# Routing and group norm inside the output projections, modulation inside the first in projection, one more expert piece fetched ahead

## The diff under test

Four things are changed together. In the first layer the modulation stage goes: its row sums and turns become steps between products of the in projection, which begins with four terms of each of four jobs; the transfers are ordered for that. In both layers of the second block RMS norm, router and routing stages go. The router multiplies the raw residual with a router matrix scaled by norm gain and modulation, round by round beside the out projection; the root of each token and the shift's part are put in afterwards, and gain and shift reach the gathered tokens when they are copied. The rest of the routing is a `tail` of the projection's stage. In the odd layer group norm and gate become steps between the first products, the projection begins with the attention half, and the refill moves to the projection's stage. Each layer fetches one more expert piece ahead (8 and 10).

```diff
-PREFETCHED = ((6, 7), (6, 7, 8, 9))
+PREFETCHED = ((6, 7, 8), (6, 7, 8, 9, 10))
...
+    def keep_busy(self, bank, n):
+        for i in range(n):
+            self.nc.tensor.matmul(self.ps[:, bank, 0:384], self.ident, self.base_consts[:, 0:384], start=i == 0, stop=i == n - 1)
...
+FIRST_PIECES = (0, 2, 1, 3)
+class FirstModulations:
+    def load(self, sp):
+        K, d = self.K, self.K.dram
+        K.load(sp, 0)
+        for seg, name in ((X, "x"), (C, "ctx")):
+            sp.dma_start(K.XT[:, :, seg], d[name].rearrange("(k p) t -> p k t", p=P)).then_inc(*K.inc("moved_aside", 16))
+        for i in (1, 4, 2, 3, 5):
+            K.load(sp, i)
+        K.issued = RING
...
+    def first_half(self, pe):
+        self.sum_rows(pe, 0)
+        self.turn(pe, 0)
+        self.sum_rows(pe, 1)
+        self.turn(pe, 1)
...
+    def steps(self):
+        return [((0, 0), self.first_half), ((2, 0), lambda pe: self.sum_rows(pe, 2)), ((3, 0), lambda pe: self.turn(pe, 2)),
+                ((3, 0), lambda pe: self.sum_rows(pe, 3)), ((3, 3), lambda pe: self.turn(pe, 3))]
...
+class GroupNorm:
...
+    def add_squares(self, pe):
+        K = self.K
+        pe.wait_ge(*K.at("squares", 4))
...
+    def spread(self, pe, b):
+        K = self.K
+        if b < 2:
+            pe.wait_ge(*K.at("inverted", 1))
+        else:
+            pe.wait_ge(*K.at("scaled", b - 1))
...
+    def steps(self):
+        mean = lambda b: lambda pe: self.add_means(pe, b)
+        spread = lambda b: lambda pe: self.spread(pe, b)
+        return [((0, 0), mean(0)), ((0, 0), mean(1)), ((1, 0), mean(2)), ((1, 0), mean(3)), ((2, 2), self.add_squares),
+                ((3, 3), spread(0)), ((4, 1), spread(1)), ((4, 3), spread(2)), ((5, 1), spread(3))]
+    def follow(self, job):
+        return job | dict(needs=lambda n: self.K.at("gated", n - 3), needed_from=4)
+def out_and_routing_stage(K, routing, ahead, group):
...
+        jobs = [feature_job(K, fb // 4, fb % 4 * P, P, K.HT[:, :, X], None, evac=gated_add_of(K, 2, fb, 0), only="dve", order=LATE_HEADS)
+                for fb in range(KD)]
+        jobs[0] = group.follow(jobs[0])
+        beside |= dict(before=group.beside(), steps=group.steps() + beside["steps"], early=(SUMS, 4))
+    gemm_stage(K, 2, jobs, "out_projection", ahead=ahead, banks=SUMS, tail=routing, **beside)
...
+                           8: ((hf[:, 0:2048], sub(hf[:, 0:2048], 0)), (hf[:, 2048:4096], sub(hf[:, 2048:4096], 2)))}
...
+                           10: ((HT[:, :, X], lambda k, c: HT[:, 4 * k + c.start // T, X]), (None, self.scattered(K)))}
...
+class Routing:
+    def beside(self):
+        last = len(self.rounds) - 1
+        at = lambda i: 2 * i + 3
+        steps = [((1, 4), self.sum_shift), ((2, 4), self.turn_shift)]
+        steps += [((at(i), 4), lambda pe, i=i: self.take_round(pe, i)) for i in range(last)]
...
+    def take_round(self, pe, i):
+        K, (s, r) = self.K, self.rounds[i]
+        pe.wait_ge(*K.at("dve_evacuated", 2 * i + 2))
...
+            pe.wait_ge(*K.at("h_kept", i))
+        for k in (2 * r, 2 * r + 1):
+            for t in (2 * s, 2 * s + 1):
+                last = K.nc.tensor.matmul(K.ps[32 * t:32 * t + NE, SUMS, 0:P], self.scaled[:, s, k, :], self.tokens(k, t),
+                                          start=k == 0, stop=k == KD - 1)
+        last.then_inc(*K.inc("logits_done"))
+        for t in (0, 1):
+            for k in (0, 1):
+                at = (2 * t + k) * P
+                last = K.nc.tensor.transpose(K.ps[:, SPREAD, at:at + P], self.tokens(2 * r + k, 2 * s + t), K.ident)
+        last.then_inc(*K.inc("h_transposed"))
...
+    def pe(self, pe):
+        K = self.K
+        self.take_round(pe, len(self.rounds) - 1)
+        pe.wait_ge(*K.at("logits_kept", 1))
+        K.nc.tensor.transpose(K.ps[:, 5, 0:P], self.rows, K.ident).then_inc(*K.inc("logits_turned"))
+        K.keep_busy(0, 8)
+        pe.wait_ge(*K.at("affinities", 1))
+        for t in range(2):
+            last = K.nc.tensor.transpose(K.ps[:, 4, t * P:(t + 1) * P], self.aff[:, t, :], K.ident)
+        last.then_inc(*K.inc("affinities_turned"))
+        K.keep_busy(0, 7)
+        pe.wait_ge(*K.at("masked", 1))
...
+        K.keep_busy(0, 2)
+    def sp(self, sp):
+        K = self.K
+        if self.n_seg == 2:
+            self.b.load_piece(K, sp, 8)
+        else:
+            self.b.load_piece(K, sp, 10)
+            sp.wait_ge(*K.at("sums_done", 1))
+            self.b.load_rest(K, sp, 10)
...
-    y = rwkv(K, m)
...
     buffers = ExpertBuffers(K, 1)
+    rwkv(K, m)
+    first = K.issued
+    K.issued += RING
     def ahead(sp):
         buffers.load_router(K, sp)
-        for i in (6, 8, 9):
+        for i in range(first, first + RING):
+            if i % RING not in m.idle_slots:
+                K.load(sp, i)
+        for i in (6, 8, 7):
             buffers.load_piece(K, sp, i)
-    out_proj_stage(K, 2, 1, ahead=ahead)
-    experts(K, buffers)
+        sp.wait_ge(*K.at("gated", 4))
+        buffers.load_piece(K, sp, 9)
+    experts(K, buffers, ahead, GroupNorm(K, m, buffers.B[:, 1860:1988]))
```

More of the change, by code:

```diff
@@ L295, in gemm_stage @@
 def gemm_stage(K, npieces, jobs, name="gemm", feed=None, also=(), before=None, ahead=None, banks=NBANK, steps=(), act_at=(), dve_at=(),
-               late=None, early=(0, 0)):
+               late=None, tail=None, early=(0, 0)):
     nc, first = K.nc, K.cursor
@@ L335, in _ @@
                 K.end_moves(sp, late[1])
+            if tail:
+                sp.wait_ge(*K.at("products_done", len(jobs)))
+                tail.sp(sp)
         @block.tensor
@@ L385, in _ @@
                 last.then_inc(*K.inc("products_done"))
+            if tail:
+                tail.pe(pe)
         @block.scalar
@@ L397, in _ @@
                     job["evac"]("act", bank_of(job, j), act).then_inc(*K.inc("act_evacuated"))
+            if tail:
+                tail.act(act)
         @block.vector
@@ L413, in _ @@
                     job["evac"]("dve", bank_of(job, j), dve).then_inc(*K.inc("dve_evacuated"))
+            if tail:
+                tail.dve(dve)
         @block.gpsimd
@@ L417, in _ @@
                 before["pool"](pool)
+            if tail:
+                tail.pool(pool)
     K.cursor += npieces
@@ L533, in filled @@
     return jobs if state is None else (jobs, (done, free))
[L536 to L597, removed]
@@ new lines, with __init__, reload, sum_rows @@
+FIRST_PIECES = (0, 2, 1, 3)
+class FirstModulations:
+    def __init__(self, K, rows):
+        self.K, self.first = K, K.cursor
+        self.rows = rows.rearrange("p (n c) -> p n c", n=EARLY)
+        self.bias = K.col("b_mod0", 0, 48)
+    def load(self, sp):
[6 more added lines that the diff above has]
+        K.issued = RING
+    def reload(self, sp):
+        K = self.K
+        for i in range(EARLY):
+            sp.wait_ge(*K.at("rows_done", i + 1))
+            K.load_next(sp)
+    def sum_rows(self, pe, i):
+        K, nc = self.K, self.K.nc
+        pe.wait_ge(*K.landed(self.first + i))
+        w = K.slot(self.first + i)
+        for k in range(KD):
+            for j in range(4):
+                last = nc.tensor.matmul(K.ps[32 * j:32 * j + 32, SUMS, i * P:(i + 1) * P], K.sil[:, 0, k, :],
+                                        w[:, k, j * P:(j + 1) * P], start=k == 0, stop=k == KD - 1)
+        last.then_inc(*K.inc("rows_done"))
+    def turn(self, pe, i):
+        K = self.K
+        pe.wait_ge(*K.at("rows_kept", i + 1))
+        if i:
+            pe.wait_ge(*K.at("columns_kept", i))
+        K.nc.tensor.transpose(K.ps[:, SPREAD, i * P:(i + 1) * P], self.rows[:, i, :], K.ident).then_inc(*K.inc("columns_done"))
+    def keep_rows(self, act, i):
+        K = self.K
+        act.wait_ge(*K.at("rows_done", i + 1))
+        K.nc.scalar.activation(self.rows[:, i, :], K.ps[:, SUMS, i * P:(i + 1) * P], ACT.Copy).then_inc(*K.inc("rows_kept"))
+    def keep_columns(self, dve, i):
+        K = self.K
+        dve.wait_ge(*K.at("columns_done", i + 1))
+        piece = FIRST_PIECES[i]
+        got = K.ps[:, SPREAD, i * P:(i + 1) * P].rearrange("p (j r) -> p r j", r=32)
+        at = slice(4 * piece, 4 * piece + 4)
+        for seg in range(2):
+            last = K.nc.vector.scalar_tensor_tensor(out=K.modcols[:, 0, seg, at], in0=got[:, seg, :], scalar=float(piece // 2),
+                                                    in1=self.bias[:, at], op0=ALU.add, op1=ALU.add)
+        last.then_inc(*K.inc("columns_kept"))
+    def modulate_chunk(self, side, k):
+        K = self.K
+        for s in range(2):
+            out, x, sh, sc = K.HT[:, k, SEGS[s]], K.XT[:, k, SEGS[s]], mod(K, 0, s, k), mod(K, 1, s, k)
+            if side == "act":
+                last = K.nc.scalar.activation(out, x, ACT.Identity, bias=sh, scale=sc)
+            else:
+                last = K.nc.vector.tensor_scalar(out, x, sc, sh, ALU.mult, ALU.add)
+        last.then_inc(*K.inc(("even_modulated", "odd_modulated")[k % 2]))
+    def first_half(self, pe):
```

(186 more changed lines are left out.)

288 lines of the change are left out of this document (176 added, 112 removed).

## The computation

```python
px = modulate(x, sh1, sc1) @ w_in[l]              # first block: x*(1+scale)+shift, then the in projection
...
y = head_group_norm(y_lat[0] + y_lat[1], gn_g, gn_b) * lat[6]      # second block, odd layer: 8 heads of 64, then the gate
y = jnp.concatenate([y_rw, y_na], -1) @ w_out                      # recurrence half and attention half
...
x = x + g1 * y
h = rms_norm_2(x, norm2_g[i]) * (1.0 + sc2) + sh2
x = x + g2 * expert_choice_ffn(h, router, w1, w3, w2)              # even layer: the context tokens too
...
aff = softmax(h @ router)                          # 16 experts
gate, idx = top_k(swapaxes(aff, 1, 2), 32)         # every expert takes 32 tokens
hid = silu(xs @ w1) * (xs @ w3)                    # xs = h[idx]; three 1024x1024 matrices for each expert
ys = (hid @ w2) * gate                             # added back at idx
```

## Where the time went without the edit

| what | us |
|---|---|
| median of three runs (lowest, highest) | 3064.14 (3063.98, 3066.82) |
| the profiled execution, its span | 3064.72, 3062.6 |
| TensorE busy in the span | 2651.3 (87%) |
| VectorE busy | 1337.9 (44%) |
| ScalarE busy | 481.5 (16%) |
| packets of the main DMA queue, share of 16 engines | 52.4% |

### One profiled run, no edit

How to read it: one execution, slowest core, us unless ns; L and a number is a source line. 1 busy time by engine, 2 the same in 40 slices (tenths; PEclk the granted TensorE clock), 3 DMA queues, 4 the chain that set the end, 5 groups by cost and what they waited for, 6 DMA issues and landing times. The chain is left out here.

```text
span 3062.6 us, 45060 instructions
## 1 busy us (share of the span) xinstructions
PE 2651.3 (87%) x19762; PEld 1652.2 (54%) x19762; DVE 1337.9 (44%) x2508; ACT 481.5 (16%) x1165; POOL 26.4 (1%) x48
## 2 busy tenths in 40 slices
PE   6989999999998999988979989889978797765655
PEld 3457844446767888735743333345458686432323
DVE  1875488533473876686321111131476763100001
ACT  1023200000212000235221010020050402100000
POOL 0000000000000000000000000000000000000000
PEclk8999999999999999998989999989889898888888
DMA  8530255332341676120259999961110026799998
GB/s 340 205 138 10 98 196 220 143 159 110 110 193 70 261 285 239 63 88 15 102 201 427 428 428 427 428 273 32 43 36 29 2 86 250 314 427 427 428 427 353
DMA packets 66466, 651.34 MB, mean 213 GB/s; under 512 B 14816, under 2 KB 25696, under 8 KB 26592
## 3 DMA queue, kind: packets, MB, share of 16 engines
q1 hardware_dynamic: 66272, 648.47, 52.4%
HBM read 644.12 MB, written 4.33 MB: 212 GB/s over the span
## 5 line engine op out<-in xcount | busy, mean ns | idle before, releaser
L367 PE MATMUL ps<-HT,ring 128*128 128x256 f32 (+1 forms) x3152 | 906.0, 447 | 24.7 <-DMA ring<-in_w_in 10.9
L367 PEld LDWEIGHTS ps<-HT,ring 128*128 128x128 f32 x3152 | 596.0, 191 | 306.1 <-issue 237.4
L2176 PE MATMUL ps<-ring,arena 128*32 128x256 f32 (+1 forms) x2976 | 370.9, 501 | 110.0 <-DMA ring<-in_moe_w 105.6
L460 DVE SCALAR_TENSOR_TENSOR acc<-ring,sil,acc 128x512 f32<-128x512 f32 x616 | 411.8, 745 | 0.0
L367 PE MATMUL ps<-arena,ring 128*128 128x256 f32 (+3 forms) x1232 | 372.7, 463 | 3.4 <-PEq L661 2.2
L2176 PEld LDWEIGHTS ps<-ring,arena 128*32 128x32 f32 (+1 forms) x2976 | 139.8, 129 | 316.9 <-issue 196.1
L367 PEld LDWEIGHTS ps<-arena,ring 128*128 128x128 f32 (+2 forms) x1232 | 229.8, 188 | 138.6 <-issue 118.6
L980 DVE SCALAR_TENSOR_TENSOR XT<-ps,modcols,XT 128x256 f32<-128x256 f32 x132 | 59.6, 481 | 296.2 <-PE ps L367 166.7
L2197 PE MATMUL ps<-ring,arena 128*32 128x256 f32 x960 | 82.4, 503 | 65.9 <-DMA ring<-in_moe_w 65.9
L2197 PE MATMUL ps<-ring,conv 128*64 128x512 f32 x512 | 115.8, 596 | 26.8 <-DMA ring<-in_moe_w 26.1
L367 PE MATMUL ps<-ring,HT 128*128 128x512 f32 (+1 forms) x288 | 105.1, 522 | 0.0
(11 more groups left out here) (390 smaller groups left out, 2575.8 us busy)
## 6 DMA issues: line engine op xcount, KB each, us to landing
ring<-in_moe_w SPq DMA_DIRECT2D x186, 2048.0 KB, 25.6
ring<-in_w_mod SPq DMA_DIRECT2D x24, 2048.0 KB, 8.2
ring<-in_ada_w SPq DMA_DIRECT2D x24, 2048.0 KB, 8.1
ring<-in_w_up SPq DMA_DIRECT2D x16, 2048.0 KB, 12.1
ring<-in_w_down SPq DMA_DIRECT2D x16, 2048.0 KB, 12.4
ring<-in_w_in SPq DMA_DIRECT2D x10, 2048.0 KB, 10.4
ring<-in_od_w_in SPq DMA_DIRECT2D x6, 2048.0 KB, 25.8
arena<-in_moe_w SPq DMA_DIRECT2D x10, 1024.0 KB, 7.9
```

The source lines that it names most:

```text
L367: last = nc.tensor.matmul(bank_of(job, j), lhsT, rhs, start=n == 0, stop=n == len(terms) - 1)
L460: ins = nc.vector.scalar_tensor_tensor(out=acc, in0=weights[:, k, :], scalar=s, in1=acc, op0=ALU.mult, op1=ALU.add)
L2176: last = nc.tensor.matmul(K.ps[M * j:M * j + M, 2 * (e % 2) + i, 0:FW], xs[:, e // 4 % 2, e % 4, 4 * h + k, :], weights((m, e, h), k, slic ...
```

## A guess before measuring

Both expert loops were taken as bound by their weights (1.01 of the DMA engines at 427 GB/s), so an earlier start ends them earlier. The terms 8 + 6 + 20 = 34 us off 3064.14 gave 3030 us, range 3017 to 3045.

## Measured

The edit saved 1.4% of the run time.

The changed kernel took 3021.09 us (median; 3019.66 to 3028.37) against 3065.19 us before, a ratio of 0.9861 with a 95% interval of 0.9843 to 0.9878: 44 us less. Measured once more without any alteration it took 3024.99 us against 3058.97 us, a ratio of 0.9882 (0.9865 to 0.9900): 34 us less. Over both measurements the medians are 3023.5 us (8 runs) and 3061.6 us (18 runs, with those beside the experiments), 38 us apart. The two profiled executions, 3064.72 us before and 3028.37 us after, differ by 36 us, and that can be followed in the rows.

What follows compares the result with a forecast made beforehand.

Steps and rivals of the forecast that it cites:

- Term of the odd layer: Recurrence's end through the odd expert loop: gather near 2601 us, 14 us, plus 1 faster gather, 4.9 extra piece: 20 us.
- the tail behind it: Odd layer, between the projection with group norm and routing products inside and the gather: 20 us.
- Term of the even layer: Even out projection and expert loop: norm and stage boundaries go, loop starts perhaps 4 us earlier; counted as 6 us.
- the extra piece: Even expert loop: worth little, since three pieces outside the ring free no slot and the queue idles meanwhile.
- Term of the start: First in projection: begins at about 29 us, not 41.66; some 6 us of row sums between products; about 8 us gain.
- The way to a slower kernel: Both projections: TensorE, in program order, stalls on VectorE's norm and routing chains; loops start later, about 3075 us; slower 0.04.

## Review

### Why the prediction came true, and where its sum was off

The forecast was 3030 us (3017 to 3045), made of 8 us at the start, 6 us in the even layer and 20 us in the odd one. Measured were 3021 and 3025 us, 34 to 44 us less than before; the rows of the two traces give 36 us. That the sum came so near is in part luck: the odd layer gave 4 us more than forecast and the start 2 us less, and the even layer's term came out by another split than the forecast's.

- **The main cause is that the odd layer's expert loop starts earlier.** From the recurrence's end to the gather, the first products of the expert stage, pass 58.4 us instead of 76.6, and the loop, bound by its weights (427 GB/s, 1.01 of the DMA engines before and after), ends as much earlier. With group norm and gate alone put back as stages, the stretch took 65.0 us and the kernel 3034.3 us. So 6.6 of the 18.2 us come from the hidden group norm. Another 5.2 us had gone already in that run, with the norm still a stage: the refill was no stage of its own (1.7 us), and the norm took 8.9 and not 12.4 us, at a granted clock of 0.95 and not 0.55. The remaining 6.5 us are the routing's, by difference of that run with the old kernel: the tail is 13.3 us shorter, the projection 6.8 us longer.
- **Term of the odd layer: 20 forecast, 24.0 by the rows.** The projection with norm and routing inside was put at 40 us and took 40.4. The step that was off is the tail behind it, put at 20 us: it took 15.6. Its serial chain, from the turn of the router's rows to the gather, is about as long as it was, 13.7 us against 14.3. But between the projection's end and that turn 1.9 us are left, where norm, router and their stage boundaries had taken 14.6. The turn, before and after:

```profile
2600.53 0.48 PE L2042 MATMUL ps<-base_consts,arena 128*128 128x128 f32 x1 [0.76 <-DVE arena L2049]
```

```profile
2570.91 0.33 PE L2216 MATMUL ps<-base_consts,arena 128*128 128x128 f32 x1
```

The granted clock is not the reason: without the products that only keep TensorE busy it was 0.65 in this tail, with them 1.00, and the tail took 15.5 and 15.6 us. The loop itself was 5.2 us shorter than before; without the two extra pieces it was 4.3 us longer again, where 4.9 were forecast for its piece.
- **Term of the even layer: 6 forecast, 6.4 by the rows, by another split.** The loop was to start 4 us earlier, and the extra piece was to add little. The first expert product came 7.5 us earlier (5.7 us up to the gather, 1.8 behind it); 1.1 us were lost up to the recurrence's end, in a stretch that scatters by some 6 us between traces. That the extra piece is worth little there was right for the reason given: without both extra pieces the even loop took 471.4 us, with them 471.3, and a stretch of the queue fell from 0.97 to 0.53 busy while no slot of the ring was freed.
- **Term of the start: 8 forecast, 6.7 us at the first modulation rows, 5.6 at the even out projection.** The projection began at 29.7 us where about 29 was forecast. The slip is in the sum: a start at 29 and not 41.7 us, less some 6 us of row sums between the products, leaves 6.7 us and not 8, and 6.7 were measured. With the old start alone put back, the first modulation rows came 6.3 us later and the even out projection 4.3 us later; the kernel took 3027.5 us, which by itself is not clear of the unaltered kernel's times.
- **The way to a slower kernel**, TensorE stalling in program order on VectorE's chains, did not come about: in both projections the waits on VectorE are under 0.8 us each. It was near, though. With the router's rounds moved behind the projection, everything else kept, the even layer needed 93.3 us from projection to gather, more than the 89.1 us of the old chain, and the kernel took 3032.8 us (3025.0 us unaltered in the same set). About 2 of the 9.8 us that this layer lost are an estimate of what the granted clock cost, which fell to 0.53 behind the projection. The gain of the routing lies in its place between the products, where a round costs 1.04 us of TensorE instead of 2.07 us or more of serial time; that norm and router stages are gone would not have been enough.
- **The products that only keep TensorE busy** were not a term of the forecast and are worth 3.8 us by the rows (3028.8 us without them, a time that does not settle it alone). Without them the granted clock was 0.61 and 0.78 in the even tail and gather, with them 1.00; the even gather's 32 instructions took 5.29 us without and 3.81 us with them. The Trainium skill, page "TensorE: Matmul & The Clock Gate", Part 1, says that the throttled state is the default and activity releases it; the trace agrees, down to its being activity without use.

### What to carry to other kernels

A serial chain on VectorE and ScalarE is best split into rounds that run between the products of the stage ahead, since TensorE pays only for the products and not for the waits; the same rounds in a row behind the products may cost more than the stages they replace, as the even layer showed (93.3 against 89.1 us). A piece fetched ahead outside the ring saves its transfer only if the queue has something to load meanwhile: count how long no slot is freed against the bytes still queued. Where the next stage is bound by transfers, judge a change by when that stage's first slot is freed.

### What was not expected of the hardware

- The issue of a transfer can hold SyncE for long. Timeline of SyncE in the changed kernel:

```profile
3.07 3.37 SPq L568 DMA_DIRECT2D XT<-in_ctx  x1
6.48 6.17 SPq L272 DMA_DIRECT2D ring<-in_w_mod  x1
12.69 0.43 SPq L272 DMA_DIRECT2D ring<-in_w_in  x1
```

An issue takes 0.4 us, but the token load `ctx` took 3.37 us and the piece behind it 6.17 us. The prologue's stage ends only when SyncE is through, so the first row product moved from 11.84 to 15.04 us. It cost nothing that the rows show: TensorE then waited 4.27 us for the second piece of modulation weights.

- A gather's copy with two operands from memory costs more: four of them took 0.79 us as plain copies and 1.50 us with gain and shift, so that the first expert product waits 1.59 instead of 0.88 us for ScalarE. The Trainium skill, page "ScalarE: Activation LUTs", section "What ACT_TABLE_LOAD costs", gives about 93 ns for each per-partition operand; eight of them would be 0.74 us, an estimate from that page, and the rows show 0.71.

- The norm after the recurrence ran at a granted clock of 0.55 after 3.12 us without a product, and at 0.95 after 1.44 us, in the kernel before and in the one with group norm as a stage. The two stretches differ in their transfers as well (DMA share 0.93 and 0.01), and no run separates the two; but transfers alone do not lower the clock, for in the odd projection of the changed kernel it was 1.00 at a DMA share of 0.95.
